# Modulation products by inner slices over four column groups, and keys turned two tiles behind

### What does this kernel compute?

```python
for layer in range(DEPTH):                                   # 2 layers, D = 1024
    mod = split(silu(c) @ ada_w[layer] + ada_b[layer], 6)    # ada_w: (2, 1024, 6144) f32
    cmod = split(silu(c_ctx) @ ada_w[layer] + ada_b[layer], 6)
    hl = rms(x, norm1_g) * (1 + sc1) + sh1                   # 1024 rows
    hc = rms(ctx, norm1_g) * (1 + csc1) + csh1               # 256 rows
    ... = split(h @ w_in + b_in)
    # latent attention, 8 heads
    kv = (rms(ckv, kv_norm_g) @ w_ukv).reshape(n, 8, 64 + 64)
    k = rms(concat([k_nope, broadcast(k_rope)]), k_qk_g)     # 96 columns a head
    k = axial_rope(k)                                        # rows of x only
```

### Which lines change?

In the front, the 20 pieces become five blocks of four pieces. Each block is taken in eight inner slices, 40 slices in all; a slice is four products with the same weights, and each of the four column groups adds up a piece of its own. The copy by ScalarE, the product with `pick` and the sum over groups are left out; the bias is added, and the rows stored, once in a block, in four parts. A slice of `ada_w` (128 rows by 2048 columns) is one transfer, into two buffers in turn. In mla, the keys get a third buffer and the reciprocal roots a second; VectorE scales tile j-1 after it has summed tile j, and TensorE transposes and ScalarE writes out tile j-2 in the turn of tile j.

```diff
-        MODS = [(0, n) for n in range(4, 12)] + [(1, n) for n in range(12)]
+        MODS = [(0, 4), (0, 8), (1, 0), (1, 4), (1, 8)]
+        NSL = KD * len(MODS)
...
-            halves = [V(37600 + 2048 * h, (4, 512)) for h in range(2)]
+            slices = [V(37600 + 2048 * h, (4, 512)) for h in range(2)]
...
-            at_mod = [int(np.searchsorted(upto, head + (c + 0.3) * (upto[-1] - head) / (len(MODS) + 0.6))) for c in range(len(MODS))] if l == 0 else []
+            at_mod = [int(np.searchsorted(upto, head + (c + 0.3) * (upto[-1] - head) / (NSL + 0.6))) for c in range(NSL)] if l == 0 else []
             after = {m: c for c, m in enumerate(at_mod)}
-            early = sum(m < nf * 3 for m in at_mod)
-
-            def aux(c):
-                o = 20480 if c < early else 41696
-                return V(o, (512,)), V(o + 512, (512,)), V(o + 1024, (512,))
+            early = sum(m < nf * 3 for m in at_mod[5::KD])
+            assert len(after) == len(at_mod) and all(m < nf * 3 + 5 for m in at_mod[7:KD * early:KD])
+
+            def aux(b):
+
+                o = 20480 if b < early else 41696
+                return V(o, (512,)), V(o + 512, (512,))
...
             def load_mod(e, c):
-                ml, n = MODS[c]
-                w = a["ada_w"][ml].rearrange("(k p) n -> p k n", p=P)
-                if c:
-                    e.wait_ge(S("ada_mm"), 4 + c)
+
+                ml, n = MODS[c // KD]
+                if c >= 2:
+                    e.wait_ge(S("ada_mm"), 4 + c - 1)
                 else:
                     e.wait_ge(S("norm_ss"), g0 + 3)
                     e.wait_ge(S("ada_row"), 4)
-                for h in range(2):
-                    e.dma_start(halves[h], w[:, 4 * h:4 * h + 4, n * 512:(n + 1) * 512]).then_inc(S(f"ada_w{h}"), 16)
-                if c:
-                    e.wait_ge(S("ada_row"), 4 + c)
-                if c == early:
+                k = c % KD
+                e.dma_start(slices[c % 2].rearrange("p g q -> p (g q)"), a["ada_w"][ml][k * P:k * P + P, n * 512:(n + 4) * 512]).then_inc(S(f"ada_w{c % 2}"), 16)
+
+            def load_bias(e, b):
+                ml, n = MODS[b]
+                if b:
+                    e.wait_ge(S("ada_row"), 4 + b)
+                if b == early:
                     e.wait_ge(S("fm_mm"), fb + len(fm))
-                e.dma_start(aux(c)[2][0:2, :], a["ada_b"][ml, n * 512:(n + 1) * 512].partition_broadcast(2)).then_inc(S("ada_b"), 16)
-
-            def store_mod(e, c):
-                ml, n = MODS[c]
-                e.wait_ge(S("ada_row"), 4 + c + 1)
-                e.dma_start(modd[2 * ml:2 * ml + 2, n * 512:(n + 1) * 512], aux(c)[1][0:2, :]).then_inc(S("mod_out"), 16)
+                for g in range(4):
+                    e.dma_start(aux(b)[1][32 * g:32 * g + 2, :], a["ada_b"][ml, (n + g) * 512:(n + g + 1) * 512].partition_broadcast(2)).then_inc(S("ada_b"), 16)
+
+            def store_mod(e, b):
+                ml, n = MODS[b]
+                e.wait_ge(S("ada_row"), 4 + b + 1)
+                for g in range(4):
+                    e.dma_start(modd[2 * ml:2 * ml + 2, (n + g) * 512:(n + g + 1) * 512], aux(b)[0][32 * g:32 * g + 2, :]).then_inc(S("mod_out"), 16)
...
                 for m in range(len(fm) + len(tm) + 2):
                     if m == 4 and l == 0:
                         load_mod(e, 0)
-                        c = 1
-                    if m - 2 in after:
-                        store_mod(e, after[m - 2])
+                        load_mod(e, 1)
+                        c = 2
+                    if m - 2 in after and after[m - 2] % KD == 7:
+                        store_mod(e, after[m - 2] // KD)
                         st += 1
+                    if m in after and after[m] % KD == 5:
+                        load_bias(e, after[m] // KD)
...
-                def summed(m):
-
-                    if m in after:
-                        c = after[m]
-                        e.wait_ge(S("ada_mm"), 4 + c + 1)
-                        if c:
-                            e.wait_ge(S("ada_sum"), c)
-                        e.activation(aux(c)[0], ps[:, 7, :], ACT.Copy).then_inc(S("ada_cp"), 1)
...
                 def added(m):
-                    if m in after:
-                        c = after[m]
-                        e.wait_ge(S("ada_sum"), c + 1)
-                        e.wait_ge(S("ada_b"), 16 * (5 + c + 1))
-                        if c:
-                            e.wait_ge(S("mod_out"), 16 * c)
-                        _, row, bias = aux(c)
-                        e.tensor_tensor(row[0:2, :], ps[0:2, 7, :], bias[0:2, :], ALU.add).then_inc(S("ada_row"), 1)
+                    if m in after and after[m] % KD == 7:
+                        b = after[m] // KD
+                        e.wait_ge(S("ada_mm"), 4 + KD * (b + 1))
+                        e.wait_ge(S("ada_b"), 80 + 64 * (b + 1))
+                        if b:
+                            e.wait_ge(S("mod_out"), 64 * b)
+                        row, bias = aux(b)
+                        e.tensor_tensor(row, ps[:, 7, :], bias, ALU.add).then_inc(S("ada_row"), 1)
...
                     if m in after:
                         c = after[m]
-                        if c:
-                            e.wait_ge(S("ada_row"), 4 + c)
-                        for h in range(2):
-                            e.wait_ge(S(f"ada_w{h}"), 16 * (c + 2))
-                            for k in range(4):
-                                mm = e.matmul(ps[32 * k:32 * k + 32, 7, :], cT[:, 4 * h + k, :], halves[h][:, k, :], start=h == 0, stop=h == 1,
-                                              skip_group_check=True, tile_position=(0, 32 * k))
+                        b, k = divmod(c, KD)
+                        if k == 0 and b:
+                            e.wait_ge(S("ada_row"), 4 + b)
+                        e.wait_ge(S(f"ada_w{c % 2}"), 16 * (c // 2 + 2))
+                        for g in range(4):
+                            mm = e.matmul(ps[32 * g:32 * g + 32, 7, :], cT[:, k, :], slices[c % 2][:, g, :], start=k == 0, stop=k == KD - 1,
+                                          skip_group_check=True, tile_position=(0, 32 * g))
                         mm.then_inc(S("ada_mm"), 1)
-                    if m - 1 in after:
-                        c = after[m - 1]
-                        e.wait_ge(S("ada_cp"), c + 1)
-                        e.matmul(ps[0:2, 7, :], K("pick"), aux(c)[0], start=True, stop=True).then_inc(S("ada_sum"), 1)
...
-            XK = [V(30304 + 768 * n, (MH, DQK)) for n in range(2)]
+            XK = [V(n, (MH, DQK)) for n in (30304, 31072, 48608)]
...
-            sx, rx = small[:, 8:16], small[:, 16:24]
+            sx, rx = small[:, 8:16], [small[:, 16:24], small[:, 152:160]]
...
                 for j in range(NJ):
                     n = kb + j
                     e.wait_ge(S("la_mm"), n + 1)
-                    if j >= 2:
-                        e.wait_ge(S("la_xt"), n - 1)
+                    if j >= 3:
+                        e.wait_ge(S("la_xt"), n - 2)
                     for b in range(2):
                         kv = ps[:, 2 + 2 * (j % 2) + b, :].rearrange("p (h q) -> p h q", h=4)
-                        e.activation(XK[j % 2][:, 4 * b:4 * b + 4, 0:DN], kv[:, :, 0:DN], ACT.Copy).then_inc(S("la_cp"), 1)
+                        e.activation(XK[j % 3][:, 4 * b:4 * b + 4, 0:DN], kv[:, :, 0:DN], ACT.Copy).then_inc(S("la_cp"), 1)
                         e.activation(VV[:, j, 4 * b:4 * b + 4, :], kv[:, :, DN:DN + DV], ACT.Copy).then_inc(S("la_cp"), 1)
                     if j + 1 < NJ:
                         columns(e, j + 1)
...
                     e.wait_ge(S("la_cp"), 4 * (n + 1))
                     if j:
                         e.wait_ge(S("la_s"), n)
-                    e.activation(SQK, XK[j % 2], ACT.Square).then_inc(S("la_sq"), 1)
-                    if j:
-                        keys_out(e, j - 1)
+                    e.activation(SQK, XK[j % 3], ACT.Square).then_inc(S("la_sq"), 1)
+                    if j >= 2:
+                        keys_out(e, j - 2)
                     if j >= 2:
                         q_copies(e, jo, j - 2)
+                keys_out(e, NJ - 2)
                 keys_out(e, NJ - 1)
...
                 for j in range(NJ):
                     n = kb + j
+                    if j >= 3:
+                        e.wait_ge(S("la_xt"), n - 2)
+                    kr = TM[:, j, TM_KR:TM_KR + DR].unsqueeze(1).broadcast_to([P, MH, DR])
+                    e.tensor_copy(XK[j % 3][:, :, DN:DQK], kr).then_inc(S("la_kr"), 1)
+                    e.wait_ge(S("la_s"), n + 1)
                     if j >= 2:
-                        e.wait_ge(S("la_xt"), n - 1)
-                    kr = TM[:, j, TM_KR:TM_KR + DR].unsqueeze(1).broadcast_to([P, MH, DR])
-                    e.tensor_copy(XK[j % 2][:, :, DN:DQK], kr).then_inc(S("la_kr"), 1)
-                    e.wait_ge(S("la_s"), n + 1)
```

(37 more changed lines are left out.)

### What does the profiler show before the change?

How to read it: one execution, slowest core, us unless ns; L and a number is a source line. 1 busy time by engine, 2 the same in 40 slices (tenths; PEclk the granted TensorE clock), 3 DMA queues, 4 the chain that set the end, 5 groups by cost and what they waited for, 6 DMA issues and landing times. The chain is left out here.

```text
span 4543.3 us, 52602 instructions
## 1 busy us (share of the span) xinstructions
PE 4027.5 (89%) x21052; PEld 2743.8 (60%) x21052; DVE 1446.7 (32%) x2996; ACT 1029.9 (23%) x2143; POOL 641.6 (14%) x798
## 2 busy tenths in 40 slices
PE   8999679689989599999997999668799895999998
PEld 3467578456654378888885578657466543444444
DVE  1001576655542411111111001766555424111111
ACT  2100341355641000000001100441556510000000
POOL 0000375400000001111110000564100000000000
PEclk9999755789999799999998999656899996999999
DMA  6434110000013357777775101200000133988986
GB/s 202 144 110 136 49 44 1 13 1 1 1 58 120 130 205 245 259 257 262 261 264 172 28 19 26 58 1 13 1 1 1 41 136 130 322 304 313 324 310 203
DMA packets 317772, 586.78 MB, mean 129 GB/s; under 512 B 28946, under 2 KB 70866, under 8 KB 316578
## 3 DMA queue, kind: packets, MB, share of 16 engines
q1 hardware_dynamic: 305316, 546.72, 34.5%
q0 software_dynamic: 12288, 37.75, 3.6%
HBM read 546.52 MB, written 37.91 MB: 129 GB/s over the span
## 5 line engine op out<-in xcount | busy, mean ns | idle before, releaser
L2134 PE MATMUL ps<-arena 128*128 128x160 f32 x4096 | 562.8, 300 | 3.7 <-DVE arena L2217 3.7
L2134 PEld LDWEIGHTS ps<-arena 128*128 128x128 f32 x4096 | 559.0, 191 | 10.0 <-issue 10.0
L2165 PE MATMUL ps<-arena 128*128 128x512 f32 x1024 | 445.1, 595 | 2.9 <-DVE arena L2217 2.9
L1670 PE MATMUL ps<-arena 96*128 96x512 f32 (+1 forms) x800 | 343.7, 567 | 50.2 <-ACT arena L1419 47.7
L545 PE MATMUL ps<-arena 128*128 128x256 f32 (+3 forms) x1856 | 384.0, 368 | 0.0
L545 PEld LDWEIGHTS ps<-arena 128*128 128x128 f32 x1856 | 332.4, 191 | 63.2 <-issue 20.9
L1419 ACT ACTIVATE arena<-ps,small 128x512 f32<-128x512 f32 (+1 forms) x400 | 275.7, 696 | 320.8 <-DVE small L1589 305.5
L2165 PEld LDWEIGHTS ps<-arena 128*128 128x128 f32 x1024 | 195.6, 191 | 249.5 <-issue 249.5
L489 PE MATMUL ps<-arena 128*128 128x512 f32 (+1 forms) x896 | 339.5, 539 | 6.9 <-DMA arena<-in_w_in 4.1
L1269 PE MATMUL ps<-arena 64*128 64x64 f32 (+1 forms) x2160 | 224.9, 401 | 75.5 <-POOL arena L1024 48.6
L1670 PEld LDWEIGHTS ps<-arena 96*128 96x128 f32 x800 | 153.4, 204 | 215.2 <-ACT arena L1419 105.3
(11 more groups left out here) (330 smaller groups left out, 4494.1 us busy)
## 6 DMA issues: line engine op xcount, KB each, us to landing
arena<-in_ex_w_gate SPq DMA_DIRECT2D x64, 2048.0 KB, 8.1
arena<-in_ex_w_up SPq DMA_DIRECT2D x64, 2048.0 KB, 13.0
arena<-in_ex_w_down SPq DMA_DIRECT2D x64, 2048.0 KB, 11.2
arena<-in_ada_w SPq DMA_DIRECT2D x42, 1024.0 KB, 7.1
arena<-in_w_in SPq DMA_DIRECT2D x20, 512.0 KB, 4.6
arena<-nmd SPq DMA_DIRECT2D x18, 512.0 KB, 4.6
xnd<-arena SPq DMA_DIRECT2D x18, 512.0 KB, 2.9
arena<-in_w_out SPq DMA_DIRECT2D x4, 2048.0 KB, 10.5
```

The costliest lines, as they stand in the source:

```text
L1670: e.matmul(ps[:, k, 0:w], QT[q_no(j) % 2][0:DQK, h, :], KT[0:DQK, h, 512 * k:512 * k + w], start=True, stop=True)\
L2134: mm = e.matmul(ps[:, 3 + f % 3, 256 * n:256 * n + tw], w[:, k, f * P:(f + 1) * P], XT[:, k, 0:tw], start=k == 0, stop=k == KD - 1)
L2165: mm = e.matmul(ps[:, 2 + 2 * h + n, :], XT[:, k, 0:P], w[:, k, 512 * h:512 * h + 512], start=k == 0, stop=k == KD - 1)
```

### How fast was the old version?

| what | value |
|---|---|
| time, median of 3 runs (lowest to highest) | 4546.86 us (4544.72 to 4547.01) |
| the profiled execution's own time | 4545.15 us |
| span of the profile | 4543.3 us |
| TensorE matmul busy | 4027.5 us (89%) |
| TensorE weight load busy | 2743.8 us (60%) |
| VectorE, ScalarE, GpSimd busy | 1446.7, 1029.9, 641.6 us |
| 100 to 480 us (front of layer 0) | TensorE busy throughout, granted clock 1.00 |
| 843 to 905 us (keys of layer 0) | TensorE busy 40.37 of 62.00 us, granted clock 0.82 |
| 3186 to 3232 us (keys of layer 1) | TensorE busy 26.77 of 46.00 us, granted clock 0.80 |

### What was predicted before the run?

TensorE, busy without a gap at full clock in layer 0's front, was taken as the bound there. Front 17 plus keys 8 gave 25 us less, from 4546.9 to 4522 us, range 4510 to 4536.

### Did it help?

Change in run time: -0.45%.

| kernel | median us (lowest to highest) | ratio to before, 95% interval |
|---|---|---|
| before | 4546.6 (4543.96 to 4549.42), 6 runs | |
| changed | 4527.28 (4519.65 to 4530.92), 6 runs | 0.9955 (0.9944 to 0.9965) |

A forecast was written before the change was run, and what follows sets the result against it.

The forecast's parts named there:

- The front's term: Layer 0's front: 40 single-quartet slices take 41 us against 58.9 us for old pieces and row sums; 17 us less counted.
- No wait came in at the front's end: End of layer 0's front: little or no wait expected, though the last slice stands some ten microseconds nearer the end.
- The rival: Layer 0's front: a lone quartet costs 1.93 us, 40 slices 77 us, kernel 4557 us; chance of slower 0.05.
- the keys' term: Keys in mla: transposing a tile later removes TensorE's 2.63 us wait; 0.4 us for each of 20 tiles, 8 us.
- The loop: Keys in mla: the 4.44 us period between sums of squares is kept, so only tiles slower than it gain.

### Why the direction was right and the keys' part was too large

**The main cause.** TensorE has no gap in layer 0's front (100 to 480 us busy throughout, at a granted clock of 1.00, the upper of its two levels, 2.4 GHz), so what is inserted there lengthens it. The change removes 20 products that add four row groups up. With these products alone left out of the kernel before, the front ended 22.9 us earlier (its last transposes began at 472.47 instead of 495.38 us) and the kernel took 4521.82 instead of 4547.31 us. The change gives part of that back: it puts 40 single quartets (four products side by side in four column groups) into the projection where the kernel before had them in 20 pairs. With the front's change alone the last transposes began at 478.91 us, 16.5 us earlier than before and 6.4 us later than with the 20 products alone left out, and the kernel took 4527.33 us. The 6.4 us go with 20 more places at which the projection is broken into, 0.32 us for each extra break. In the changed kernel the front ended 15.9 us earlier than before.

**The front's term, 17 us, was sized well, in part by luck.** It was worked out as 58.9 us of old products less 41 us of new ones. The new quartets took 42.6 us, which leaves 16.3 us, and 15.9 to 16.5 were measured. But these are busy times, and a break costs more than them: a lone product counted at 1.02 us cost 1.15 us in the stage. The forecast did not count breaks, and it did no harm, since their number stayed the same: the kernel before broke into the projection at 20 pairs and, one output tile later, at 20 sums, the changed one at 40 quartets. The five rows of the projection's products between 100 and 520 us add up to 343.5 us before, 343.9 us in the changed kernel, and 339.0 us with the 20 sums left out, where only 20 breaks remain. The Trainium skill, "TensorEngine Tiling (Array Packing)", section Key Properties, says that a change of tiling mode drains TensorE. That is in line with the 0.32 us for each extra break; no run here tells the drain from other costs of a break.

**No wait came in at the front's end, as forecast.** The last rows are stored at 471.43 us and read back from 473.53 us on, while TensorE has 8.96 us of projection from 470.57 us; the last transposes follow without idle time at 479.46 us.

**The rival, that a lone quartet would cost the 1.93 us of an old piece of two, fell**: 42.6 us for 40 is 1.06 us each, and the front became shorter.

**The step that failed is the keys' term: 8 us forecast, about 4 measured.** The mla stages were shorter by 1.4 and 2.9 us in the changed kernel, and by 2.0 and 2.7 with the keys' change alone. Three traces with the old code of the keys and two with the new one, paired in any way, give 2.3 to 5.7 us for both layers together. The forecast took 0.4 us for each of 20 tiles, an average that no row gave. It held that the loop from one sum of squares to the next stays at 4.44 us and that only longer turns of it (a turn is one tile) gain. The first half failed; the second came out, but its size did not follow from the wait that was taken away.

- *The loop did not stay; it went to 5.06 us.* The forecast looked at which operations are in the loop, and not at what would now run beside them. The change moves VectorE's scaling of 128x768 elements (0.95 us) to just behind the sum, where GpSimd's first small operation runs. That operation went from 0.24-0.41 us to 0.87 us and ended 0.1 us behind the scaling. With VectorE's rotation of the tile (the axial rope) put ahead of the scaling, so that other VectorE work stood beside it, the operation took 0.24 us again, and the loop 4.46 us. The Trainium skill, "SBUF — State Buffer", section "SBUF: two separate sides", says that VectorE and GpSimd share a port pair as an exclusive lock, which a VectorE operation with two SBUF inputs that starts first holds to its end against a GpSimd operation that reads SBUF. The trace agrees: the scaling has two inputs in SBUF, started at 841.45 and ended at 842.40 us; the small operation started at 841.63 and ended at 842.50. The five short turns of each layer together grew by 2.7 us.
- *The long turns gained, but were held by something that the change leaves in place.* The four longer turns became shorter by 5.5 us together in layer 0 and by 6.7 in layer 1. Three of them still take 7.9 to 9.8 us, since steps of the first tile's queries stand in them: in the longest, TensorE waits 3.46 us for ScalarE's copy of the first half of the queries, and the next keys' projection stands behind the second half in its program. With the queries' steps taken out, each of the nine turns of layer 0 took 5.42 us or less and their total fell from 55.7 to 45.0 us. The clock adds to the longest of them: TensorE was at a granted clock of 0.50 (1.2 GHz) while it made the second half. In the kernel with the rotation ahead this turn took 10.20 us in layer 0, where the clock over it was 0.67, and 7.05 us in layer 1 at 1.00, so some 3 us of it went with the lower clock. TensorE's wait for the scaled tile did become shorter, from 20.0 to 10.2 us over the ten turns of layer 0, but the nine intervals between their sums fell by 2.9 us only, since other things now ended last in them.

So 12.2 us of gain in the long turns met 5.4 us of loss in the short ones, 6.7 us net between the first and the last sum of the two layers. Of this 1.3 us were lost behind the last tile, where the first scores begin 8.2 and 8.0 us after the last sum instead of 7.3 and 7.6, and about 1 us in the attention behind it, whose code is the same. That leaves the 4.3 us by which the two mla stages of the changed kernel are shorter.

**The sum.** Forecast were 17 + 8 = 25 us less; 19.3 were measured, and the traces account for about 16 + 4. The front's larger term kept the total near the forecast. That the keys add their part to the front's is seen in the lengths of the stages and not in the time: the front's change alone took 4527.33 us, the whole change 4527.28. Making the loop short again did not help: with the rotation ahead of the scaling the last four short turns of layer 0 became 0.5 to 0.6 us shorter each, but the mla stages took 505.48 and 460.29 us against 505.27 and 460.80, since the turns with queries end when the queries allow it.

### What carries over to other kernels?

Where TensorE has no gap, count inserted products by the whole time they add and not by their busy time, and count the breaks on both sides of the change: here the same quartets in twice as many places cost 0.32 us for each extra break, but the 20 sums that went had been breaks too. When operations are reordered on VectorE, look at what GpSimd will be doing beside them: a small GpSimd operation inside a loop can last to the end of a long VectorE one, as here with 0.87 us in place of 0.24. An average wait is no measure of what taking it away brings; go turn by turn, find what holds the long ones, and look at the clock in them.

### What did the runs show of the hardware that was not expected?

- A GpSimd TENSOR_SCALAR on 128x8 elements took 0.24 or 0.41 us beside VectorE operations of 128x128, and 0.87 us when it started 0.18 us after one of 128x768 with two SBUF inputs, that is, until 0.1 us behind that one's end.
- Forty quartets of 128x512 f32 products, each in four column groups, took 42.6 us of TensorE when inserted one by one and 38.5 us when inserted in pairs; with nothing else inserted the front ended 6.4 us later in the first case.
- One step of the keys' loop, with a half of the queries' projection in it, took 7.05 us at a granted clock of 1.00 and 10.20 us where the clock over it was 0.67.
